# Attention exponentials over three key tiles instead of two, in an encoder block on eight cores

## The chip, the cores and the metric

The kernel runs on the 8 cores of one Trainium2 chip. Each core computes one element of the batch, with no exchange between cores. The time is the device time of the slowest core, in microseconds (us).

## What is computed

One encoder layer over x of 2048 positions by 1024 channels, cut to what matters:

```python
h = rms_norm(x) * (1 + scale_m) + shift_m
q_a, kv_a, k_rope, conv_in, gate_logits = split(h @ w_in)
q = rms_norm(q_a) @ w_q_up            # 8 heads of 64 + 32 (rotated)
kv = rms_norm(kv_a) @ w_kv_up         # per head 64 keys, 64 values
p = softmax(q @ k.T / sqrt(96))       # 8 heads, 2048 x 2048
y_a = (p @ v) @ w_attn_o
y_b = silu(layer_norm(depthwise_conv(glu(conv_in)))) @ w_conv_out
x = x + gate_m * ((sigmoid(gA) * y_a + sigmoid(gB) * y_b) @ w_out)
x = x + gate_f * swiglu(rms_norm(x) * (1 + scale_f) + shift_f)
out = rms_norm(x)
```

## The kernel before

Everything is held transposed, channels on partitions. The 2048 positions are four groups of 512 (GT, NG). A **front** stage norms the input, projects it and convolves; an **attention** stage follows, and a **late** stage has gates, output projections and the feed-forward part. The planner (`plan`, `front_order`) writes out one order for the whole kernel; each engine walks through the same list and runs its share of every entry, so each engine's queue is in the order of the list, and semaphores alone tie the engines. A semaphore pair for each of the eight PSUM banks (`fl`, `fr`) says full and free; `begin` makes TensorE wait until the bank's last user has freed it.

**Attention.** There are 32 heads to work through (8 heads for each of four groups of 512 queries), and for each 16 key tiles of 128 keys. A step takes two key tiles, so a head is 8 steps and the stage 256. In a step TensorE makes two score tiles (`S_pair`, L942) of 128 keys by 512 queries in two banks. ScalarE takes the exponential of both in one instruction (L1126) and writes bf16 into one of three buffers `pT`. TensorE multiplies them with the values (`PV_pair`, L960), whose other 64 columns are ones, so that the sum of the exponentials comes out beside the result. Banks 0 to 3 hold scores in two pairs in turn, banks 4 and 5 the value sums of even and odd heads, and banks 6 and 7 (FILL) other work in turn. The list puts the scores of step n+2 ahead of the values of step n; scores of step n+2 wait for exponential n, the values of step n too. After a head's last values VectorE takes a reciprocal (L1377) and multiplies (L1379).

**Fillers.** Other work is put into the list of attention between scores and values, at places given by step: projections of query heads (`qh`: two matmuls, L847, then the rotation on VectorE, L1252), eight blocks of modulation columns (`mods`: 32 narrow matmuls, L819, an addition on VectorE, L1175, their weights loaded by POOL, L740), and the layer norm of the convolution, in eight pairs (`zn`: subtract L1347, multiply L1349, scale and shift L1352, one behind the other on VectorE; `zt`: a Tanh on ScalarE, L1138, five steps later; `zy`: L1356 on VectorE, two steps later). Four of the pairs take their Tanh in attention, four after it. Behind the second exponential ScalarE also runs two operations for the layer norm's scale (L1129, L1131).

**Late stage.** Its matmul groups (`lin`, L814) take banks in the order LAST, 6 and 7 first. For banks under 6 `begin` waits for all exponentials, for 4 and 5 also for the last products. The first groups are a gate (`ga`, eight matmuls) and the attention output (`wao`, four).

Of the kernel before, what the change touches and what calls it, by code (L numbers as in the profile page):

```python
# [13 lines left out]
S = 2048  # L14
# [27 lines left out]
NPT = 3  # L42
FILL = (6, 7)
SIDE = (1, 3, 5)
LAST = (6, 7, 0, 1, 2, 3, 4, 5)
LATE = ("ga", "gb", "wao", "wco", "wo", "g", "u", "d", "st1", "st2")


class Table:
# [55 lines left out]
    def late_weight(self, label):  # L105
# [3 lines left out]
        if n >= NP:  # L109
            freed = ends[n - NP]  # L110
        elif n < NW:
            freed = [x for i, x in enumerate(self.rings["w"]) if i % NW == n][-1]
        else:
            freed = ("pv", 64 * NG)
# [6 lines left out]
def front_order(t):  # L121
# [169 lines left out]
    for k in range(16):  # L291
# [5 lines left out]
        if k == 0:  # L297
            out(("qst", 3), 7)
# [5 lines left out]
        elif k < 5:  # L304
            small("kn", 3, (k - 1,), 6 + k % 2)
        elif k < 9:
            small("v", 3, (k - 5,), 6 + k % 2)
        if k == 2:
            do("dg", 0, (14, 15))
        if k in (10, 11):  # L310
            out(("qh", 0, k - 10), k - 4)
# [6 lines left out]
def cst(t, k):  # L318
    if k == 0:
        t.use(("cm",), 4)  # L320
        t.use(("cq",), 5)
# [4 lines left out]
def plan():  # L326
# [57 lines left out]
    def late_tile(label):  # L384
        n = t.ring("p", label, NTP)
        if n < NTP:
            freed = ("zsl", 4) if n < 2 else ("ao", NH * NG) if n == 2 else t.free(("qh", NG - 1, NH - 1))
# [82 lines left out]
    fills["n"] = 0  # L470
    at = {}
    for hd in range(2, NH):
        at.setdefault(8 * hd - 12, []).append(("qh", 0, hd))
    for g in range(1, NG):
        for hd in range(NH):
            at.setdefault(64 * g - 64 + 8 * hd + 10, []).append(("qh", g, hd))
    for i, n in enumerate((84, 100, 116, 132, 148, 168, 200, 232)):
        at.setdefault(n, []).append(("mods", i + 1))
    for j in range(8):
        for kind, n in (("zn", 3), ("zt", 8), ("zy", 10))[0:3 if j < 4 else 1]:  # L480
            at.setdefault(n + 13 * j, []).append((kind, j))
# [38 lines left out]
def build_nc():  # L520
# [67 lines left out]
    pT = [U3[:, 8192:9216], U3[:, 9216:10240], xha[:, 0:1024]]  # L588
# [13 lines left out]
    sqa = sb("sqa", [128, NSQ * GT], BF16)  # L602
    sq = [sqa[:, i * GT:(i + 1) * GT] for i in range(NSQ)]
# [27 lines left out]
    def gcol(g):  # L631
# [10 lines left out]
                "S", "exp", "pv", "rc", "ao", "tg", "mt", "wdm", "fx", "fy", "xg", "rsp", "oe"])  # L642

    with contextlib.ExitStack() as stack:
# [143 lines left out]
        def _(e):  # L788
# [36 lines left out]
            def conv_st(k):  # L825
# [102 lines left out]
            def S_pair(g, n):  # L928
                N = 64 * g + n
                hd, kp = n // 8, n % 8  # L930
                if kp == 0:
                    need(T.free(("qh", g, hd)))
                if N == 0:
                    e.wait_ge(s["krd"], 32 * NG)
                if N < 2:
                    for b in (2 * N, 2 * N + 1):
                        need(T.free(T.before[b]))
                else:
                    e.wait_ge(s["exp"], N - 1)
                for i in range(2):  # L940
                    kt = 2 * kp + i
# [576 lines left out]
```

## Time and profile before

| what | value |
|---|---|
| median of 3 runs | 1200.68 us (1200.41 to 1201.1) |
| span of the profiled execution, slowest core (core 6) | 1199.2 us |
| spans of the eight cores | 1194.6 to 1199.2 us |
| mean granted TensorE clock of the cores | 0.987 to 0.990 |
| TensorE busy | 1107.9 us, 92% |
| VectorE busy | 581.7 us, 49% |
| ScalarE busy | 544.3 us, 45% |
| GpSimd busy | 177.9 us, 15% |

The profile is one execution; its span runs from the first to the last instruction of the slowest core, and no other time of that execution is given. A row of the timeline has the start and the duration, then the engine, the line of the kernel, the operation and the tiles, output first; "x2" are two instructions merged. In brackets stands the idle time before it and who ended it. PE is TensorE, DVE VectorE, ACT ScalarE. Matmul rows include the pipeline's length, so one of 512 columns shows 0.38 us where the next starts 0.22 later.

### The profile page before, as it was taken

To read this page: it belongs to the slowest core of one execution; us is meant where nothing else is said; L and a number is where in the kernel's file an instruction comes from. 1 tells how busy PE (TensorE), PEld (TensorE's weight loads), DVE (VectorE), ACT (ScalarE), POOL (GpSimd) and SP (SyncE) were. 2 spreads that over 40 slices of the span, in tenths; PEclk is the share of its full clock that TensorE was granted. 3 is DMA by queue.
4 is the path that set the end of the run, shared out by engine and by line. 5 is a ranking of instruction groups with operands and counts; after the bars stand their busy time and mean duration, and the time that the engine had idled before them with its cause. 6 is when DMAs were issued, how large, how long until landed. Compare 5 with 4: busy or idle time off the path is not lost.

```text
span 1199.2 us, 17400 instructions; the slowest of 8 cores (1194.6 to 1199.2 us)
## 1 busy us (share of the span) xinstructions
PE 1107.9 (92%) x5205; PEld 480.2 (40%) x5308; DVE 581.7 (49%) x723; ACT 544.3 (45%) x713; POOL 177.9 (15%) x331
## 2 busy tenths in 40 slices
PE   1498899899999999999989999999999989999995
PEld 0243344333443333444434444444444434444442
DVE  5627864798855655445444334112734543433113
ACT  1556375999999998322731111113222721111112
POOL 1116410000110001221111111111111111111101
PEclk9999999999999999999989999999999989999998
DMA  9985130001432222996545455455994556555524
GB/s 168 173 196 106 27 61 9 10 18 19 71 60 47 36 36 28 154 203 109 71 57 84 71 79 74 64 81 91 204 199 73 71 71 80 79 71 73 73 31 140
DMA packets 69317, 100.98 MB, mean 84 GB/s; under 512 B 20976, under 2 KB 28656, under 8 KB 69232
## 3 DMA queue, kind: packets, MB, share of 16 engines
q0 software_dynamic: 41024, 68.99, 39.1%
q1 hardware_dynamic: 27776, 30.10, 9.9%
q8 instruction: 50, 0.82, 0.3%
q10 hardware_dynamic: 432, 0.79, 0.2%
q14 instruction: 35, 0.29, 0.1%
HBM read 153.21 MB, written 8.39 MB: 135 GB/s over the span
## 4 chain that ended last, share of the span: by engine, by line
PE 84%; ACT 6%; DMA 4%; issue 3%; DVE 2%; POOL 0%; POOLq 0%; ACTq 0%; DVEq 0%; SPq 0%
PE psb L1017 24%; PE psb L814 20%; PE psb L1030 13%; PE psb L942 9%; PE psb L960 8%; PE psb L877 4%; DMA KV<-w_ada_c 3%; PE psb L921 3%; ACT U L1126 2%; PE psb L971 1%; ACT xha L1126 1%; PE psb L847 1%; DMA U<-x_t 1%; DVE hT L1261 1%; ACT U L1145 1%
## 5 line engine op out<-in xcount | busy, mean ns | idle before, releaser
L1126 ACT ACTIVATE U<-psb 128x1024 bf16<-128x1024 f32 x171 | 169.6, 1021 | 10.2 <-PE psb L942 9.3
L1017 PE MATMUL psb<-U,KV 128*128 128x512 bf16 x691 | 160.9, 387 | 11.5 <-ACT U L1145 10.5
L942 PE MATMUL psb<-U,KV 128*128 128x512 bf16 x500 | 149.0, 377 | 9.2 <-ACT xha L1126 4.0
L1062 ACT ACTIVATE tt<-psb 128x512 f32<-128x512 f32 x93 | 55.5, 597 | 209.9 <-PE psb L1017 117.3
L1377 DVE RECIPROCAL tt<-psb 64x512 f32<-64x512 f32 x32 | 107.4, 3355 | 76.7 <-PE psb L960 76.3
L1399 DVE SCALAR_TENSOR_TENSOR U<-psb,small,U 128x512 f32<-128x512 f32 x64 | 48.0, 751 | 152.3 <-PE psb L1030 125.8
L1017 PEld LDWEIGHTS psb<-U,KV 128*128 128x128 bf16 x704 | 69.7, 99 | 100.7 <-issue 22.2
L960 PE MATMUL psb<-U,KV 128*128 128x512 bf16 x333 | 99.6, 378 | 0.9 <-ACT U L1126 0.4
L1017 PE MATMUL psb<-U,wr 128*128 128x512 bf16 x439 | 97.4, 379 | 0.5
L1126 ACT ACTIVATE xha<-psb 128x1024 bf16<-128x1024 f32 x85 | 86.8, 1021 | 4.0 <-PE psb L942 3.8
L1062 ACT ACTIVATE wq<-psb 128x512 f32<-128x512 f32 x50 | 29.8, 596 | 111.5 <-PE psb L1017 72.6
L1155 ACT ACTIVATE U<-U 128x512 bf16<-128x512 f32 x32 | 20.1, 629 | 132.6 <-DVE U L1399 132.6
L942 PEld LDWEIGHTS psb<-U,KV 128*128 128x128 bf16 x512 | 37.7, 96 | 99.4 <-issue 82.3
L1030 PE MATMUL psb<-KV 128*128 128x512 bf16 x344 | 76.7, 379 | 0.4
L1419 DVE SCALAR_TENSOR_TENSOR tt<-tt,psb 128x512 f32<-128x512 f32 x45 | 31.0, 688 | 83.5 <-ACT tt L1062 83.5
L877 PE MATMUL psb<-hT,U 128*128 128x512 bf16 x251 | 62.1, 402 | 4.8 <-DVE hT L1268 4.1
L1017 PEld LDWEIGHTS psb<-U,wr 128*128 128x128 bf16 x448 | 43.8, 98 | 52.9
L814 PE MATMUL psb<-hT,wr 128*128 128x512 bf16 x253 | 59.8, 379 | 2.1 <-DVE U L1281 1.8
L814 PE MATMUL psb<-hT,KV 128*128 128x512 bf16 x249 | 59.5, 379 | 0.4
L1017 PE MATMUL psb<-U,cs 128*128 128x512 bf16 x250 | 57.0, 381 | 0.3
L740 POOL DMA_DIRECT2D wr<-w_ada_c x32 | 17.1, 546 | 253.5 <-PE psb L819 123.9
L814 PE MATMUL psb<-U,KV 128*128 128x512 bf16 x220 | 53.7, 379 | 0.2
(185 smaller groups left out, 1438.7 us busy)
## 6 DMA issues: line engine op xcount, KB each, us to landing
KV<-w_gu_c POOLq DMA_DIRECT2D x44, 256.0 KB, 4.4
U<-x_t SPq DMA_DIRECT2D x32, 256.0 KB, 8.1
wr<-w_ada_c POOLq DMA_DIRECT2D x32, 256.0 KB, 5.9
U<-x_t SPq DMA_DIRECT2D x16, 512.0 KB, 17.2
out<-U SPq DMA_DIRECT2D x29, 256.0 KB, 5.2
wr<-w_gu_c POOLq DMA_DIRECT2D x28, 256.0 KB, 4.7
KV<-w_ada_c POOLq DMA_DIRECT2D x4, 1024.0 KB, 31.2
KV<-w_gate_c POOLq DMA_DIRECT2D x16, 256.0 KB, 7.2
```

The lines of the kernel that those rows point to most:

```text
L814: i = e.matmul(bank(b), w[:, k, :], rhs[k], start=(k == 0), stop=(k == nk - 1))
L877: m = e.matmul(bank(b), win9[:, i, k, :], hT[:, k, gcol(g)], start=(k == 0), stop=(k == 7))
L921: m = e.matmul(bank(b), dg[k][:, d * 128:(d + 1) * 128], zP[:, k, d:d + 512], start=(d == 0), stop=(d == 8))
L942: m = e.matmul(bank(2 * (N % 2) + i), kT[:, hd, kt * 128:(kt + 1) * 128], qT[:, hd, :], start=True, stop=True)
L960: m = e.matmul(bank(4 + hd % 2), v_and_ones(kt, hd), pT[N % NPT][:, i * 512:(i + 1) * 512], start=(kt == 0), stop=(kt == 15))
L1017: m = e.matmul(bank(b), w[:, k, :], m2T[:, k, hcol(g)], start=(k == 0), stop=(k == 7))
L1030: m = e.matmul(bank(b), w[:, k % 8, :], actT[:, k, hcol(g)], start=(k == 0), stop=(k == NFF - 1))
L1062: e.activation(out=tiles[i], in_=bank(T.bank[label][0]), func=AF.Tanh, scale=0.5).then_inc(s[sem], 1)
L1126: e.activation(out=pT[N % NPT], in_=PSB[N % 2][:, :], func=AF.Exp, scale=ATTN_SCALE).then_inc(s["exp"], 1)
L1377: e.reciprocal(out=rec[o, :], in_=b[dn, lo:lo + 512]).then_inc(s["rc"], 1)
L1399: e.scalar_tensor_tensor(out=x1[:, c, hcol(g)], in0=bank(T.bank[label][0]), scalar=ghT[:, col:col + 1], in1=x1[:, c, hcol(g)], op0=ALU.mul ...
L1419: e.scalar_tensor_tensor(out=tp[i], in0=tp[i], scalar=1.0, in1=bank(T.bank[label][0]), op0=ALU.add, op1=ALU.mult).then_inc(done(label), 1)
```

## The change

A step takes three key tiles. The 512 tiles of the whole stage are numbered through, so a step may hold tiles of two heads; there are 171 steps, the last of two tiles. Scores take banks 0 to 5, three and three; the whole PSUM is one tensor, so that one exponential reads three banks. The `pT` buffers are 1536 columns wide. The value sums take banks 6 and 7 in turn, under a label of their own (`pvh`), and a filler in head n takes bank 7 - n % 2, the one that this head's values don't use. Fillers are placed by head and key tile: the projection for head n+2 at key tile 11 of head n, modulation blocks at key tile 12 of heads 15, 17 to 29, and the layer norm's parts are entries of their own, one at key tile 4 and one at 13 of heads 1 to 14, each Tanh one key tile behind the third part of its pair. The products' own semaphore is gone; banks under 6 wait for the exponentials alone in the late stage. In the front, banks 4 and 5 change places with 6 and 7. The core of the diff:

```diff
@@ -40,10 +40,17 @@
 NSQ = 4
 NXH = 3
 NPT = 3
+NKT = 16 * NH * NG
+NTR = (NKT + 2) // 3
 FILL = (6, 7)
 SIDE = (1, 3, 5)
 LAST = (6, 7, 0, 1, 2, 3, 4, 5)
 LATE = ("ga", "gb", "wao", "wco", "wo", "g", "u", "d", "st1", "st2")
+
+
+def tiles_of(n):
+
+    return range(3 * n, min(3 * n + 3, NKT))
 
 
 class Table:
...
@@ -69,7 +76,7 @@
 
     def use(self, label, b):
 
-        full = 0 if label[0] == "mods" else self.up("fl%d" % b)[1]
+        full = 0 if label[0] in ("mods", "pvh") else self.up("fl%d" % b)[1]
         self.bank[label] = (b, self.up("fr%d" % b)[1], full)
         self.latest[b] = label
 
...
@@ -384,7 +391,7 @@
     def late_tile(label):
         n = t.ring("p", label, NTP)
         if n < NTP:
-            freed = ("zsl", 4) if n < 2 else ("ao", NH * NG) if n == 2 else t.free(("qh", NG - 1, NH - 1))
+            freed = ("zsl", 4) if n < 2 else t.free(("pvh", NH * NG - 1)) if n == 2 else t.free(("qh", NG - 1, NH - 1))
             t.tile[("p", label)] = (n, freed)
         return n
 
...
@@ -467,24 +474,34 @@
     t.before = {b: t.latest[b] for b in range(6)}
     t.order.append(("S", 0, 0))
     t.order.append(("S", 0, 1))
-    fills["n"] = 0
     at = {}
+
+    def put(head, kt, label):
+        at.setdefault((16 * head + kt) // 3, []).append((head, label))
+
+    parts = [("zn", j, i) for j in range(8) for i in range(3)]
+    for j in range(4):
+        parts.insert(parts.index(("zn", j + 1, 0)) + 1, ("zy", j))
+    for i, part in enumerate(parts):
+        put(1 + i // 2, 4 if i % 2 == 0 else 13, part)
+        if part[0] == "zn" and part[1] < 4 and part[2] == 2:
+            put(1 + i // 2, 5 if i % 2 == 0 else 14, ("zt", part[1]))
     for hd in range(2, NH):
-        at.setdefault(8 * hd - 12, []).append(("qh", 0, hd))
+        put(hd - 2, 11, ("qh", 0, hd))
     for g in range(1, NG):
         for hd in range(NH):
-            at.setdefault(64 * g - 64 + 8 * hd + 10, []).append(("qh", g, hd))
-    for i, n in enumerate((84, 100, 116, 132, 148, 168, 200, 232)):
-        at.setdefault(n, []).append(("mods", i + 1))
-    for j in range(8):
-        for kind, n in (("zn", 3), ("zt", 8), ("zy", 10))[0:3 if j < 4 else 1]:
-            at.setdefault(n + 13 * j, []).append((kind, j))
-    for n in range(64 * NG):
-        if n + 2 < 64 * NG:
-            t.order.append(("S", (n + 2) // 64, (n + 2) % 64))
-        for label in at.get(n, []):
-            atom(label, FILL)
-        t.order.append(("PV", n // 64, n % 64))
+            put(8 * g + hd - 2, 11, ("qh", g, hd))
+    for i in range(8):
+        put(15 + 2 * i, 12, ("mods", i + 1))
+    for n in range(NTR):
+        if n + 2 < NTR:
+            t.order.append(("S", 0, n + 2))
+        for head, label in at.get(n, []):
+            atom(label, (7 - head % 2,))
+        for j in tiles_of(n):
+            if j % 16 == 0:
+                t.use(("pvh", j // 16), 6 + j // 16 % 2)
+        t.order.append(("PV", 0, n))
     fills["n"] = 0
     last_stage(0)
     last_stage(1)
...
@@ -600,6 +616,7 @@
     rec = tt[2]
     tp = list(tt) + [wqt.bitcast(F32)[:, i * GT:(i + 1) * GT] for i in range(2)] + [qat.bitcast(F32)[:, :]]
     sqa = sb("sqa", [128, NSQ * GT], BF16)
+    pT = [U3[:, 8192:9728], xha[:, 0:1536], sqa[:, 0:1536]]
     sq = [sqa[:, i * GT:(i + 1) * GT] for i in range(NSQ)]
     rs0 = sb("rs", [128, GT], F32)
     rs = [rs0[:, :], sqa.bitcast(F32)[:, 0:GT]]
...
@@ -619,10 +636,10 @@
     qans[1] = wrs[3][:, :].rearrange("p (k n) -> p k n", k=2)
     rsx = [rs0[:, :], reck, rs0[:, :], wrs[3].bitcast(F32)[:, :]]
 
-    PSB = [nc.alloc_psum_tensor("psb%d" % i, [128, 1024], F32) for i in range(4)]
+    PSB = nc.alloc_psum_tensor("psb", [128, 4096], F32)
 
     def bank(b, r0=0, r1=128, n=512):
-        return PSB[b // 2][r0:r1, (b % 2) * 512:(b % 2) * 512 + n]
+        return PSB[r0:r1, b * 512:b * 512 + n]
 
     def hcol(g):
 
...
@@ -795,9 +812,7 @@
                 b, n, _ = T.bank[label]
                 if label[0] in LATE and b < 6:
 
-                    e.wait_ge(s["exp"], 64 * NG)
-                    if b > 3:
-                        e.wait_ge(s["ao"], 8 * NG - 5 + b)
+                    e.wait_ge(s["exp"], NTR)
                 if n > 1:
                     e.wait_ge(s["fr%d" % b], n - 1)
                 return b, s["fl%d" % b]
...
@@ -925,40 +940,34 @@
                 elif kind == "qh":
                     q_head(label)
 
-            def S_pair(g, n):
-                N = 64 * g + n
-                hd, kp = n // 8, n % 8
-                if kp == 0:
-                    need(T.free(("qh", g, hd)))
-                if N == 0:
+            def S_tiles(n):
+                for j in tiles_of(n):
+                    if j % 16 == 0:
+                        need(T.free(("qh", j // 128, j // 16 % NH)))
+                if n == 0:
                     e.wait_ge(s["krd"], 32 * NG)
-                if N < 2:
-                    for b in (2 * N, 2 * N + 1):
+                if n < 2:
+                    for b in range(3 * n, 3 * n + 3):
                         need(T.free(T.before[b]))
                 else:
-                    e.wait_ge(s["exp"], N - 1)
-                for i in range(2):
-                    kt = 2 * kp + i
-                    m = e.matmul(bank(2 * (N % 2) + i), kT[:, hd, kt * 128:(kt + 1) * 128], qT[:, hd, :], start=True, stop=True)
+                    e.wait_ge(s["exp"], n - 1)
+                for j in tiles_of(n):
+                    hd, kt = j // 16 % NH, j % 16
+                    m = e.matmul(bank(3 * (n % 2) + j - 3 * n), kT[:, hd, kt * 128:(kt + 1) * 128], qT[:, hd, :], start=True, stop=True)
                 m.then_inc(s["S"], 1)
 
             def v_and_ones(kt, hd):
                 at = VA + (kt * 4 + hd // 2) * 192 + 64 * (hd % 2)
                 return KV[:, at:at + 128]
 
-            def PV_pair(g, n):
-                N = 64 * g + n
-                hd, kp = n // 8, n % 8
-                if kp == 0:
-                    if 8 * g + hd >= 2:
-                        e.wait_ge(s["ao"], 8 * g + hd - 1)
-                    else:
-                        need(T.free(T.before[4 + hd]))
-                e.wait_ge(s["exp"], N + 1)
-                for i in range(2):
-                    kt = 2 * kp + i
-                    m = e.matmul(bank(4 + hd % 2), v_and_ones(kt, hd), pT[N % NPT][:, i * 512:(i + 1) * 512], start=(kt == 0), stop=(kt == 15))
-                m.then_inc(s["pv"], 1)
+            def PV_tiles(n):
+                e.wait_ge(s["exp"], n + 1)
+                for j in tiles_of(n):
+                    H, kt, i = j // 16, j % 16, j - 3 * n
+                    if kt == 0:
+                        begin(("pvh", H))
+                    e.matmul(bank(6 + H % 2), v_and_ones(kt, H % NH), pT[n % NPT][:, i * 512:(i + 1) * 512], start=(kt == 0),
+                             stop=(kt == 15)).then_inc(s["pv"], 1)
 
             def sums(label, lo, hi):
 
...
@@ -989,7 +998,8 @@
                     lin(label, weight((kind, g // 2, label[2])), h(g))
                 elif kind == "wao":
                     if label[2] == 0:
-                        e.wait_ge(s["ao"], 8 * g + 8)
+                        need(T.free(("pvh", 8 * g + 6)))
+                        need(T.free(("pvh", 8 * g + 7)))
                     lin(label, weight(("wab" if g >= 2 else "wa", g // 2, label[2])), [aoT[:, g, i, :] for i in range(4)])
                 elif kind == "wco":
                     if g == 0 and label[2] == 0:
...
@@ -1119,11 +1129,13 @@
             for label in T.order:
                 kind, g = label[0], label[1]
                 if kind == "S":
-                    N = 64 * g + label[2]
+                    N = label[2]
+                    w = 512 * len(tiles_of(N))
                     e.wait_ge(s["S"], N + 1)
                     if N >= NPT:
-                        e.wait_ge(s["pv"], N - NPT + 1)
-                    e.activation(out=pT[N % NPT], in_=PSB[N % 2][:, :], func=AF.Exp, scale=ATTN_SCALE).then_inc(s["exp"], 1)
+                        e.wait_ge(s["pv"], 3 * (N - NPT + 1))
+                    e.activation(out=pT[N % NPT][:, 0:w], in_=PSB[:, 1536 * (N % 2):1536 * (N % 2) + w], func=AF.Exp,
+                                 scale=ATTN_SCALE).then_inc(s["exp"], 1)
                     if N == 1:
                         need(T.free(("cq",)))
                         e.activation(out=crs, in_=crs, func=AF.Ln).then_inc(s["cvr"], 1)
...
@@ -1331,24 +1343,27 @@
                     q_rope(label)
             need(T.full(("cm",)))
             need(T.full(("cq",)))
-            e.tensor_copy(out=cmean, in_=bank(4)).then_inc(s["fr4"], 1)
+            e.tensor_copy(out=cmean, in_=bank(6)).then_inc(s["fr6"], 1)
             need(T.free(("cm",)))
             e.tensor_tensor(out=cm2, in0=cmean, in1=cmean, op=ALU.mult).then_inc(s["m2"], 1)
             e.wait_ge(s["m2"], 1)
-            e.scalar_tensor_tensor(out=crs, in0=bank(5), scalar=EPS_LN, in1=cm2, op0=ALU.add, op1=ALU.subtract).then_inc(s["fr5"], 1)
+            e.scalar_tensor_tensor(out=crs, in0=bank(7), scalar=EPS_LN, in1=cm2, op0=ALU.add, op1=ALU.subtract).then_inc(s["fr7"], 1)
 
             for label in T.order:
                 kind, g = label[0], label[1]
                 if kind == "zn":
                     pair = zc[:, 2 * g:2 * g + 2, :]
-                    if g == 0:
-                        e.wait_ge(s["cvr"], 2)
-                        e.wait_ge(s["hv"], 1)
-                    e.tensor_tensor(out=pair, in0=pair, in1=twice(8192), op=ALU.subtract).then_inc(s["zsub"], 1)
-                    e.wait_ge(s["zsub"], g + 1)
-                    e.tensor_tensor(out=pair, in0=pair, in1=twice(8704), op=ALU.mult).then_inc(s["zmul"], 1)
-                    e.wait_ge(s["zmul"], g + 1)
-                    for k in (2 * g, 2 * g + 1):
+                    if label[2] == 0:
+                        if g == 0:
+                            e.wait_ge(s["cvr"], 2)
+                            e.wait_ge(s["hv"], 1)
+                        e.tensor_tensor(out=pair, in0=pair, in1=twice(8192), op=ALU.subtract).then_inc(s["zsub"], 1)
+                    if label[2] == 1:
+                        e.wait_ge(s["zsub"], g + 1)
+                        e.tensor_tensor(out=pair, in0=pair, in1=twice(8704), op=ALU.mult).then_inc(s["zmul"], 1)
+                    if label[2] == 2:
+                        e.wait_ge(s["zmul"], g + 1)
+                    for k in (2 * g, 2 * g + 1) if label[2] == 2 else ():
                         e.tensor_scalar(out=zc[:, k, :], in0=zc[:, k, :], scalar1=vecs[:, V_GLN + k:V_GLN + k + 1],
                                         scalar2=vecs[:, V_BLN + k:V_BLN + k + 1], op0=ALU.mult, op1=ALU.add).then_inc(s["zm"], 1)
                 elif kind == "zy":
...
@@ -1365,18 +1380,16 @@
                         gate(1)
                 elif kind == "qh":
                     q_rope(label)
-                elif kind == "PV" and label[2] % 8 == 7:
-                    hd = label[2] // 8
-                    H = 8 * g + hd
+                elif kind == "PV" and any(j % 16 == 15 for j in tiles_of(label[2])):
+                    H = tiles_of(label[2])[0] // 16
+                    hd, b = H % NH, 6 + H % 2
                     o, dn = (slice(0, 64), slice(64, 128)) if hd % 2 == 0 else (slice(64, 128), slice(0, 64))
-                    e.wait_ge(s["pv"], 8 * H + 8)
+                    e.wait_ge(s["pv"], 16 * H + 16)
                     if H:
-                        e.wait_ge(s["ao"], H)
-                    b = PSB[2]
-                    lo = 512 * (hd % 2)
-                    e.reciprocal(out=rec[o, :], in_=b[dn, lo:lo + 512]).then_inc(s["rc"], 1)
+                        need(T.free(("pvh", H - 1)))
+                    e.reciprocal(out=rec[o, :], in_=bank(b)[dn, :]).then_inc(s["rc"], 1)
                     e.wait_ge(s["rc"], H + 1)
-                    e.tensor_tensor(out=aoT[o, g, hd // 2, :], in0=b[o, lo:lo + 512], in1=rec[o, :], op=ALU.mult).then_inc(s["ao"], 1)
+                    e.tensor_tensor(out=aoT[o, H // NH, hd // 2, :], in0=bank(b)[o, :], in1=rec[o, :], op=ALU.mult).then_inc(s["fr%d" % b], 1)
                 elif kind in ("wao", "wco"):
                     first = ("ga" if kind == "wao" else "gb",) + label[1:]
                     need(T.full(label))
```

## Rows read from the trace of the kernel before

**Rows 1.** The page: the chain that ended last, share of the span by line

```profile
PE psb L1017 24%; PE psb L814 20%; PE psb L1030 13%; PE psb L942 9%; PE psb L960 8%; PE psb L877 4%; DMA KV<-w_ada_c 3%; PE psb L921 3%; ACT U L1126 2%; PE psb L971 1%; ACT xha L1126 1%; PE psb L847 1%; DMA U<-x_t 1%; DVE hT L1261 1%; ACT U L1145 1%
```

**Rows 2.** Timeline of a stretch of attention alone: start us, us, instruction

```profile
455.39 1.02 ACT L1126 ACTIVATE U<-psb 128x1024 bf16<-128x1024 f32 x1 [0.64 <-PE psb L942]
...
456.31 1.02 ACT L1126 ACTIVATE xha<-psb 128x1024 bf16<-128x1024 f32 x1
...
456.56 0.59 PE L942 MATMUL psb<-U,KV 128*128 128x512 bf16 x2
...
457.31 1.94 ACT L1126 ACTIVATE U<-psb 128x1024 bf16<-128x1024 f32 x2
```

**Rows 3.** Timeline, VectorE: reciprocals late in attention

```profile
445.62 3.35 DVE L1377 RECIPROCAL tt<-psb 64x512 f32<-64x512 f32 x1 [3.50 <-PE psb L960]
...
453.27 3.36 DVE L1377 RECIPROCAL tt<-psb 64x512 f32<-64x512 f32 x1 [3.50 <-PE psb L960]
...
461.58 3.35 DVE L1377 RECIPROCAL tt<-psb 64x512 f32<-64x512 f32 x1 [3.82 <-PE psb L960]
```

**Rows 4.** Timeline, VectorE: reciprocals in the middle of attention

```profile
389.34 3.36 DVE L1377 RECIPROCAL tt<-psb 64x512 f32<-64x512 f32 x1 [3.07 <-PE psb L960]
...
397.90 3.35 DVE L1377 RECIPROCAL tt<-psb 64x512 f32<-64x512 f32 x1 [3.21 <-PE psb L960]
...
405.84 3.36 DVE L1377 RECIPROCAL tt<-psb 64x512 f32<-64x512 f32 x1 [3.07 <-PE psb L960]
```

**Rows 5.** Timeline, ScalarE: start of attention, and the first two Tanh

```profile
209.51 1.94 ACT L1126 ACTIVATE U<-psb 128x1024 bf16<-128x1024 f32 x2 [1.41 <-PE psb L942]
...
212.59 1.01 ACT L1126 ACTIVATE xha<-psb 128x1024 bf16<-128x1024 f32 x1
...
221.56 1.28 ACT L1138 ACT_TABLE_LOAD   x1
...
238.28 1.06 ACT L1138 ACTIVATE tt<-U 128x1024 f32<-128x1024 f32 x1 [0.92 <-DVE U L1352]
239.25 1.92 ACT L1126 ACTIVATE U<-psb 128x1024 bf16<-128x1024 f32 x2
```

**Rows 6.** Timeline, TensorE: a query-head projection, and the value matmuls behind it

```profile
408.18 0.59 PE L847 MATMUL psb<-U,wq 128*128 128x512 bf16 x2
...
408.61 0.59 PE L960 MATMUL psb<-U,KV 128*128 128x512 bf16 x2
```

**Rows 7.** Timeline, TensorE: a modulation block, and the value matmuls behind it

```profile
352.31 0.94 PE L819 MATMUL psb<-small,wr 128*128 128x1 bf16 x32
...
353.12 0.59 PE L960 MATMUL psb<-U,KV 128*128 128x512 bf16 x2
```

**Rows 8.** Timeline around the end of attention

```profile
475.68 0.59 PE L960 MATMUL psb<-U,KV 128*128 128x512 bf16 x2 [0.41 <-ACT U L1126]
...
476.45 3.35 DVE L1377 RECIPROCAL tt<-psb 64x512 f32<-64x512 f32 x1 [3.07 <-PE psb L960]
...
477.83 1.03 PE L814 MATMUL psb<-U,wr 128*128 128x512 bf16 x3
...
479.90 0.69 DVE L1379 TENSOR_TENSOR U<-psb,tt 64x512 bf16<-64x512 f32 x1
```

**Rows 9.** The page's groups: a Tanh of 512 columns (us, mean ns)

```profile
L1062 ACT ACTIVATE tt<-psb 128x512 f32<-128x512 f32 x93 | 55.5, 597 | 209.9 <-PE psb L1017 117.3
```

**Rows 10.** Timeline, VectorE: layer-norm multiply and the pair behind it

```profile
235.80 1.23 DVE L1349 TENSOR_TENSOR U<-U 128x1024 f32<-128x1024 f32 x1
237.13 1.00 DVE L1352 TENSOR_SCALAR U<-U,small 128x512 f32<-128x512 f32 x2
```

**Rows 11.** Timeline: a projection's matmuls and its rotation

```profile
226.31 0.59 PE L847 MATMUL psb<-qan,wq 128*128 128x512 bf16 x2
...
227.01 0.69 DVE L1252 TENSOR_TENSOR U<-psb,cs 128x512 bf16<-128x512 f32 x1 [1.15 <-PE psb L847]
```

**Rows 12.** Groups of 350 to 620 us: a table load that waited

```profile
L1062 ACT ACT_TABLE_LOAD x2 | 2.6, 1283 | 1.3 <-PE psb L1017 1.3
```

More of the change, by code:

```diff
@@ L113, in late_weight @@
         else:
-            freed = ("pv", 64 * NG)
+            freed = ("pv", NKT)
         self.slot[label] = (n % NP, self.up("wm%d" % (n % NP), 16), freed)
@@ L297, in front_order @@
         if k == 0:
-            out(("qst", 3), 7)
+            out(("qst", 3), 5)
             t.mark(("rq", 3), "rs")
@@ L304, in front_order @@
         elif k < 5:
-            small("kn", 3, (k - 1,), 6 + k % 2)
+            small("kn", 3, (k - 1,), 4 + k % 2)
         elif k < 9:
-            small("v", 3, (k - 5,), 6 + k % 2)
+            small("v", 3, (k - 5,), 4 + k % 2)
         if k == 2:
@@ L310, in front_order @@
         if k in (10, 11):
-            out(("qh", 0, k - 10), k - 4)
+            out(("qh", 0, k - 10), k - 6)
     cst(t, 14)
@@ L319, in cst @@
     if k == 0:
-        t.use(("cm",), 4)
-        t.use(("cq",), 5)
+        t.use(("cm",), 6)
+        t.use(("cq",), 7)
     t.front.append(("cst", k))
@@ L587, in build_nc @@
     xh = [xha[:, i * GT:(i + 1) * GT] for i in range(NXH)]
-    pT = [U3[:, 8192:9216], U3[:, 9216:10240], xha[:, 0:1024]]
     cs = sb("cs", [128, S], BF16)
@@ L641, in build_nc @@
                 "dg", "cst", "cvr", "zsub", "zmul", "zm", "zt", "zsl", "zsd", "m2", "hv",
-                "S", "exp", "pv", "rc", "ao", "tg", "mt", "wdm", "fx", "fy", "xg", "rsp", "oe"])
+                "S", "exp", "pv", "rc", "tg", "mt", "wdm", "fx", "fy", "xg", "rsp", "oe"])
     with contextlib.ExitStack() as stack:
@@ L830, in conv_st @@
                 e.wait_ge(s["xh"], 32 + k + 1)
-                m = e.matmul(bank(4), blk[:, :], xh[(32 + k) % NXH], start=(k == 0), stop=(k == 15))
+                m = e.matmul(bank(6), blk[:, :], xh[(32 + k) % NXH], start=(k == 0), stop=(k == 15))
                 if k == 15:
-                    m.then_inc(s["fl4"], 1)
+                    m.then_inc(s["fl6"], 1)
                 need(T.at[("sq", ("cv", k))])
-                e.matmul(bank(5), blk[:, :], sqt(("cv", k)), start=(k == 0),
-                         stop=(k == 15)).then_inc(s["fl5"] if k == 15 else s["cst"], 1)
+                e.matmul(bank(7), blk[:, :], sqt(("cv", k)), start=(k == 0),
+                         stop=(k == 15)).then_inc(s["fl7"] if k == 15 else s["cst"], 1)
             def q_head(label):
@@ L977, in _ @@
                 if kind == "S":
-                    S_pair(g, label[2])
+                    S_tiles(label[2])
                 elif kind == "PV":
-                    PV_pair(g, label[2])
+                    PV_tiles(label[2])
                 elif kind == "mods":
@@ L1136, in _ @@
                     if g >= 4:
-                        e.wait_ge(s["pv"], 64 * NG)
+                        e.wait_ge(s["pv"], NKT)
                     e.activation(out=tz[g // 4], in_=zc[:, 2 * g:2 * g + 2, :], func=AF.Tanh).then_inc(s["zt"], 1)
```

## The prediction

> **What bounds the kernel now.** I read the chain of waits first: TensorE holds most of it, and inside attention the chain passes between the score matmuls (L942), the value matmuls (L960) and the exponential (L1126) [rows 1]. So nothing there is hidden: what the exponentials and the matmuls do to each other sets the end of attention, and after it TensorE runs on.
>
> Then the timeline of a stretch with nothing else in it [rows 2]. One exponential over two key tiles takes 1.02 us, the next starts 0.92 behind it (0.10 is overlap), but the one after that only 1.00 later. That is the loop through two score buffers: exponential 1.02, 0.15 until TensorE starts, two score matmuls 0.59, 0.15 until the exponential starts, 1.91 for two steps, 0.956 each. ScalarE could do 0.92, and TensorE has 4 x 0.216 = 0.86 of work in it [rows 6].
>
> The reciprocals mark the heads. Without other TensorE work a head of 8 steps takes 7.65; with a query-head projection 7.94, so this costs 0.29; a modulation block alone costs 0.66 (8.31), beside a projection 0.62 (8.56) [rows 3, 4]. ScalarE's other work adds whole: the two operations behind the second exponential make 2.16 of a pitch of 0.92 (1.24), the table load 1.28, each of four Tanh 0.96, one wait of Tanh for VectorE 0.92 [rows 5].
>
> Check of this account: first exponential 209.5, 255 pitches of 0.956 (243.8), then 1.02 + 0.15 + 0.59 to the last value matmul: 455.1. Extras: 30 projections 8.7, 8 modulation blocks 5.1, 1.24, 1.28, 3.8, 0.92: 21.0. Sum 476.1; the trace has 475.68 + 0.59 = 476.27 [rows 8]. It is good enough to cost the change with.
>
> **The pitch.** 512 score tiles in 256 exponentials become 171 (170 of three tiles, one of two). No row shows one of 1536 columns. From 512 to 1024 columns an instruction grows from 0.597 to 1.021, so 0.424 for a tile [rows 2, 9]. I take 0.92 + 0.425 = 1.345 for a pitch, 1.45 for a duration. Bounds: 1.34, and 1.38 if nothing is saved (1.5 x 0.92). The new buffer loop is 1.45 + 0.15 + 0.81 (three matmuls) + 0.15 = 2.56 for two steps, under 2 x 1.345 = 2.69, so ScalarE, not the loop, now sets an undisturbed pitch, with 0.14 to spare; TensorE has 6 x 0.216 = 1.29 in a step. First exponential 0.22 later, at 209.7; 170 x 1.345 = 228.7; 1.02 + 0.15 + 0.59: 440.1 against 455.1, **15.0 less**.
>
> **The projections**, 0.43 each: score matmuls 0.65, projection 0.43, value matmuls 0.65 make 1.73 until the next scores start; less 1.345 and the spare 0.14 leaves 0.24. The same sum on the old step (1.29 - 0.956 = 0.34) is 0.05 above the measured 0.29, so I take 0.20. Bounds 0.1 and 0.3. Four of the 30 fall two steps behind a Tanh, where TensorE waits anyway: nothing, or 0.2 if that cover is gone. Eight share a head with a modulation block. 18 x 0.20 = 3.6.
>
> **Modulation blocks** (0.81 of TensorE [rows 7]) move to heads 15, 17 ... 29, key tile 12, in the bank that the projection of key tile 11 has just taken. So they wait for VectorE's rotation (L1252) of it. In heads 15, 21 and 27 the projection is one step earlier: 1.73 + 1.29 + 0.81 - 2.69 - 0.14 = 1.0, say 0.95 each. In heads 17, 19, 23, 25 and 29 both fall in one step: the matmuls end 0.59 after their start, 0.11 later VectorE starts, 0.69 for it [rows 11], 0.10 back: 1.49 in place of 0.43. Behind the waiting block stand the value matmuls, and behind them the scores ScalarE needs: 0.65 + 1.49 + 0.81 + 0.65 - 1.345 - 0.14 = 2.11, say 2.06 each. Sum 13.2. Bounds: 8 if the wait isn't felt, 15.
>
> **Tanh** (four, in heads 2, 4, 6, 8) moves from five pairs behind its input to the same step. Counted from the issue of the previous head's last value matmul, 476.11 in rows 8: the reciprocal starts 0.34 later, it and the product end at 4.48, the third layer-norm part takes 1.00 [rows 10], hand-over 0.1: about 5.55. ScalarE is through the exponential before the Tanh at about 4.05 (2 steps of 1.345 to the step of key tile 5, 2 more until that exponential is through, less 0.9 to 1.3 for where the head began within a step). **1.5 x 4 = 6.0 of new waiting** against 0.92. Bounds 2 and 8. The four Tanh stay 3.8. The table load stays 1.28: another one waited first and loaded behind the wait [rows 12].
>
> **VectorE.** The projections lose their own banks and take the one of the head before, free when its product is done: 4.48 + 0.1 after that head's last matmul. TensorE gets there at 4.73 to 5.16 (four steps less 0.22 to 0.65). Hidden by 0.15 to 0.6. A head's value matmuls in turn wait for the rotation of the projection before. In heads 1, 4, 7, 10, 13 a layer-norm part (1.23 [rows 10]) stands ahead of the rotation: 0.34 + 4.1 + 1.2 + 1.2 + 0.7 + 0.1 = 7.6 against 7.3 wanted, 0.2 to 0.3 each, head 4 covered by its Tanh: 0.9. VectorE's content of a head up to head 14 is 4.1 + 0.7 + 2 x 1.2 = 7.2 against 7.4 a head. It is just covered; bounds 0 and 5.
>
> Extras now: 1.24 + 1.28 + 3.8 + 6.0 + 3.6 + 13.2 + 0.9 = 30.0, end of attention 470.1, **6.2 less than 476.3**.
>
> **Behind attention.** The second late matmul group (wao, L814) used a free bank and started at 477.83. It now takes bank 7, where the last head was, and needs its product, which ends at 479.90 + 0.69 [rows 8]. With 0.1 to hand over TensorE starts it at 480.7: 2.9 lost, no cover, the queue is in order. The diff of the front only renames banks; counted nothing, since its bank waits are the same; up to 0.3 in the first scores. Weight loads (L740, on POOL's queue) of the late stage start when attention ends, as before, with more time; those of a modulation block still have two heads each.
>
> Sum: -6.2 + 2.9 = -3.3. The profiled execution has a span of 1199.2, the median is 1.5 above it: 1195.9 and **1197.4 us**. A measurement of this kernel can tell about 0.2% (2.4 us) from no change; the forecast is just beyond it.
>
> **The rivals.**
> *The wide exponential saves nothing per tile* (ends slower). Place: L1126 in every step. At 1.38 the pitch costs 170 x 0.035 = 6.0 more: +2.7, 1203.4. It decides from 1.36 (no gain) and from 1.38 (slower). For it: no row has a read of three banks. Against: the growth of 0.424 from one bank to two. Chance 0.1. The Trainium skill (ScalarE: Activation LUTs, What ACT_TABLE_LOAD costs) gives an ACTIVATE with immediates 186 ns + 0.833 ns a column, 93 of it overlapped: by its figures the pitch is an estimated 1.373 and the sum 1202.2. By the same rule the pitch of two tiles would be 0.946; the trace has 0.92, so it disagrees in the fixed part.
>
> *VectorE becomes the bound in heads 1 to 14.* If its work comes to 7.8 a head, its lag passes through the two bank waits to TensorE: 0.4 in ten heads without Tanh, 4 us: 1201.4. For it: 0.2 to spare a head is little, and hand-overs between its parts may cost more than I count. Against: each duration in the 7.2 is from a row. Chance 0.2.
>
> *The new waits don't bite.* If the Tanh waits (6.0) and the same-bank waits (5 x 1.1) are mostly absorbed, by VectorE reaching its parts earlier than I have it: -9 to -14, say 1190. For it: such waits are my reading of the order, no row has them. Against: the in-order queues. Chance 0.2.
>
> **How the numbers follow.** The forecast has 0.5, with its own range 1194 to 1200.5: about 0.3 of it beyond 2.4 us faster, 0.2 within. The third rival adds 0.2 to faster; the second 0.13 to same and 0.07 to slower; the first 0.1, to slower. Faster 0.5, same 0.33, slower 0.17. The range 1191.5 to 1203.5 takes the bounds of pitch, waits and lag, and leaves out the far half of the third rival and what is worse than the first.
>
> **What would show it.** L1126 1.45 long, 1.34 to 1.35 from start to start where undisturbed; three reciprocals without extras about 21.5 apart; Tanh idle 1.5 for VectorE's L1352 four times; TensorE idle 1.1 before L819 in five heads; 2.9 idle before the second late group, released by L1379. Wrong if the pitch is over 1.36, if TensorE stands before projections in heads 1 to 14, or if Tanh doesn't wait.

## The result, and the profile after

The changed kernel takes 1206.11 us (median of 4 runs) against 1200.55 of the kernel before on the same chip: ratio 1.0047, 95% interval 1.0032 to 1.0062. It is slower by 5.6 us where 3.3 us faster was forecast, outside the range.

Three stages, cut at the first score matmul and at the start of the last value matmul, show where; the table has the second and the third. The times behind attention are means of the eight cores; for attention of the changed kernel the table has the value of seven cores, which agree within 0.1.

| | before | after | forecast for after |
|---|---|---|---|
| attention | 267.1 | 266.8 | 260.9 |
| behind attention | 723.2 | 728.7 | 726.1 |

One core of the changed kernel took 268.2 for attention. In the profile of experiment 2, below, two cores are left out, whose granted clock was 0.81 over long stretches. The start of attention varies by up to 7 us between the cores of one run; the profiled spans of the slowest cores are 1199.2 and 1204.3. For core 6 of the changed kernel the two cuts stand in the lists of its score and value matmuls:

```profile
L956 PE MATMUL psb<-U,KV x512: 375/378/635, 206.4 to 470.9; 128*128 128x512 bf16 x171
L969 PE MATMUL psb<-sqa,KV x170: 376/379/634, 213.5 to 473.2; 128*128 128x512 bf16 x170
```

**The exponential** did what was forecast. From the lists of its instructions (duration ns min/median/max):

```profile
L1137 ACT ACTIVATE U<-psb x57: 1432/1451/1525, 207.3 to 469.1; 128x1536 bf16<-128x1536 f32 x57
```

Timeline of an undisturbed stretch, weight loads left out, to be held against [rows 2]:

```profile
464.01 0.81 PE L956 MATMUL psb<-U,KV 128*128 128x512 bf16 x3
464.65 0.81 PE L969 MATMUL psb<-xha,KV 128*128 128x512 bf16 x3
465.07 1.49 ACT L1137 ACTIVATE U<-psb 128x1536 bf16<-128x1536 f32 x1
465.35 0.81 PE L956 MATMUL psb<-U,KV 128*128 128x512 bf16 x3
466.00 0.81 PE L969 MATMUL psb<-sqa,KV 128*128 128x512 bf16 x3
466.40 1.50 ACT L1137 ACTIVATE xha<-psb 128x1536 bf16<-128x1536 f32 x1
466.70 0.81 PE L956 MATMUL psb<-U,KV 128*128 128x512 bf16 x3
```

Score matmuls start 1.34 and 1.35 apart, the forecast 1.345. ScalarE's starts are 1.33 apart but each row is a little longer than the one before, so its ends are 1.34 apart; read the pitch off TensorE here. The 1536 columns take 1.45.

**The Tanh** waits as forecast: 1.24 before the table load, and three more. The timeline, and two rows of the waits in attention (total us, times, longest):

```profile
228.22 1.45 ACT L1137 ACTIVATE sqa<-psb 128x1536 bf16<-128x1536 f32 x1
230.91 1.28 ACT L1150 ACT_TABLE_LOAD   x1 [1.24 <-DVE U L1367]
232.20 1.06 ACT L1150 ACTIVATE tt<-U 128x1024 f32<-128x1024 f32 x1
...
234.74 0.81 PE L956 MATMUL psb<-U,KV 128*128 128x512 bf16 x3 [3.04 <-ACT U L1137]
```

```profile
PE psb L834 <- DVE U L1264: 5.3, 5, 1.1
...
ACT tt L1150 <- DVE U L1367: 4.8, 3, 1.9
ACT xha L1137 <- PE psb L956: 4.1, 6, 2.2
ACT L1150 <- DVE U L1367: 1.2, 1, 1.2
```

4.8 + 1.2 = 6.0 of idle time before the four Tanh, and 5 x 1.06 before five modulation blocks: both totals are what the prediction had. The last line of the timeline is the part that it had not followed further: TensorE sits idle for 3.04 us meanwhile. On core 3 the score and value matmuls behind that gap read

```profile
230.73 1.05 PE L956 MATMUL psb<-U,KV 128*128 128x512 bf16 x3 [3.05 <-ACT U L1137]
231.58 1.48 PE L969 MATMUL psb<-U,KV 128*128 128x512 bf16 x3
...
232.86 1.48 PE L956 MATMUL psb<-U,KV 128*128 128x512 bf16 x3
```

1.48 for three in place of 0.81: TensorE at 1.2 instead of 2.4 GHz. The rows of busy time by stretch give the granted clock of core 3 as 0.83 from 230 to 240 us; the kernel before has 1.00 throughout attention. Core 6, whose timeline stands above, is the one core of the eight that kept the full clock behind this gap: its matmuls show 0.81.

**A modulation block** in one step with its projection, to be held against [rows 7]:

```profile
355.46 0.59 PE L862 MATMUL psb<-U,wq 128*128 128x512 bf16 x2
357.11 0.94 PE L834 MATMUL psb<-small,wr 128*128 128x1 bf16 x32 [1.05 <-DVE U L1264]
357.91 0.81 PE L969 MATMUL psb<-xha,KV 128*128 128x512 bf16 x3
```

**Behind attention**, to be held against [rows 8]:

```profile
473.42 1.89 PE L829 MATMUL psb<-hT,wr 128*128 128x512 bf16 x8
...
478.05 1.39 PE L829 MATMUL psb<-U,wr 128*128 128x512 bf16 x4 [2.75 <-DVE U L1392]
479.23 3.25 PE L829 MATMUL psb<-hT,wr 128*128 128x512 bf16 x8
...
482.32 1.03 PE L829 MATMUL psb<-U,wr 128*128 128x512 bf16 x4
```

The second group stands 2.75 us before the last head's bank (2.9 forecast), and then it and the third take 4.27 where such a pair takes 2.59: half clock again, 1.7 us more. Seven of the eight cores show it; core 0 waits as long and keeps its clock.

### The profile page after: what moved, and what is told of

Same layout as the page of the kernel before. It is cut to its first block, busy times and chain, and to the rows that moved or that the text cites. A ratio compares the mean times of both kernels' runs of the same rounds, so it can differ in the third digit from the quotient of the medians.

```text
span 1204.3 us, 16990 instructions; the slowest of 8 cores (1196.1 to 1204.3 us)
## 1 busy us (share of the span) xinstructions
PE 1107.7 (92%) x5308; PEld 485.9 (40%) x5308; DVE 581.7 (48%) x723; ACT 531.8 (44%) x628; POOL 177.1 (15%) x331
## 4 chain that ended last, share of the span: by engine, by line
PE 86%; DVE 4%; ACT 3%; issue 3%; DMA 2%; SPq 1%; POOLq 0%; DVEq 0%; POOL 0%; ACTq 0%
PE psb L1027 24%; PE psb L829 20%; PE psb L1040 13%; PE psb L956 9%; PE psb L969 9%; PE psb L892 5%; PE psb L936 3%; DMA U<-x_t 2%; PE psb L980 1%; PE psb L862 1%; DVE tt L1390 1%; PE psb L834 1%; ACT U L1157 1%; DVE hT L1273 1%; DVE xha L1420 0%
## 5 line engine op out<-in xcount | busy, mean ns | idle before, releaser
L1027 PE MATMUL psb<-U,KV 128*128 128x512 bf16 x704 | 160.4, 386 | 11.1 <-ACT U L1157 10.9
L956 PE MATMUL psb<-U,KV 128*128 128x512 bf16 x512 | 138.7, 380 | 11.5 <-ACT U L1137 6.2
L1027 PEld LDWEIGHTS psb<-U,KV 128*128 128x128 bf16 x704 | 69.6, 99 | 100.7 <-issue 22.1
L1137 ACT ACTIVATE U<-psb 128x1536 bf16<-128x1536 f32 x57 | 83.3, 1461 | 9.5 <-PE psb L956 8.8
L1137 ACT ACTIVATE sqa<-psb 128x1536 bf16<-128x1536 f32 (+1 forms) x57 | 83.0, 1456 | 7.3 <-PE psb L956 6.8
L1137 ACT ACTIVATE xha<-psb 128x1536 bf16<-128x1536 f32 x57 | 83.4, 1463 | 4.6 <-PE psb L956 4.1
L956 PEld LDWEIGHTS psb<-U,KV 128*128 128x128 bf16 x512 | 43.7, 97 | 82.4 <-issue 49.0
L829 PE MATMUL psb<-U,KV 128*128 128x512 bf16 x224 | 54.2, 379 | 0.0
```

The lines of the kernel that those rows point to most:

```text
L829: i = e.matmul(bank(b), w[:, k, :], rhs[k], start=(k == 0), stop=(k == nk - 1))
L956: m = e.matmul(bank(3 * (n % 2) + j - 3 * n), kT[:, hd, kt * 128:(kt + 1) * 128], qT[:, hd, :], start=True, stop=True)
L1027: m = e.matmul(bank(b), w[:, k, :], m2T[:, k, hcol(g)], start=(k == 0), stop=(k == 7))
L1137: e.activation(out=pT[N % NPT][:, 0:w], in_=PSB[:, 1536 * (N % 2):1536 * (N % 2) + w], func=AF.Exp, scale=ATTN_SCALE).then_inc(s["exp"], 1)
```

## The experiments

The first three take one part each of this reading, the fourth all three together. Theory A in them is the account above.

### 1. The last head's bank comes last

```diff
-LAST = (6, 7, 0, 1, 2, 3, 4, 5)
+LAST = (6, 0, 1, 2, 3, 4, 5, 7)
```

> The changed kernel with one edit: the late groups take the banks in the order 6, 0, 1, 2, 3, 4, 5, 7, so that the second group no longer takes the last head's bank. Theory A (the second late group waits 2.75 us for the last head's product, and behind that idle time TensorE runs at half clock for about 3 us, 2.6 more): the stage behind attention 5.4 us shorter than the changed kernel's 728.7 (mean of the cores), no TensorE idle time before the second late group, attention still 266.8, time 1206.1 - 5.4 = 1200.7, about the kernel before. Rival B (the bank wait alone, the slower clock there would come anyway): 2.8 shorter, 1203.3, and the first late groups still show about 0.4 us between matmul starts. Rival C (the late stage is longer for another reason, such as weights that land later): no shorter, 1206.

Measured: ratio to the kernel before 1.0006 (0.9997 to 1.0015), so 4.9 us less than the changed kernel. Attention 266.8 on seven cores, 268.2 on one; behind it 722.6, 6.1 less. TensorE passes from one group to the next:

```profile
474.70 1.89 PE L829 MATMUL psb<-hT,wr 128*128 128x512 bf16 x8
476.43 1.03 PE L829 MATMUL psb<-U,wr 128*128 128x512 bf16 x4
477.29 1.89 PE L829 MATMUL psb<-hT,wr 128*128 128x512 bf16 x8
```

Theory A; B and C fall. Its price of the slow clock, 2.6, was too high, though: the rows above show 1.7, on seven cores of eight. With the wait that makes 4.2 of the 6.1, and what the rest is comes under what stays open. This one bank was worth more than the whole gain that was forecast.

### 2. Modulation blocks two key tiles later

```diff
-        put(15 + 2 * i, 12, ("mods", i + 1))
+        put(15 + 2 * i, 14, ("mods", i + 1))
```

> The changed kernel with one edit: the modulation blocks go in at key tile 14 instead of 12, so never in the step of the projection whose bank they take. Theory A (in five heads they wait 1.06 us for the rotation in VectorE, in TensorE's queue ahead of the value matmuls): no TensorE idle time before these matmuls, attention 266.8 - 5 x 1.1 = 261.3, time 1200.6. Rival D (the wait is absorbed, since ScalarE has exponentials to do meanwhile): attention within 1 us of 266.8, time 1206.

Measured: ratio 0.9983 (0.9972 to 0.9995), 7.7 us less than the changed kernel. Attention 260.9 on the cores with one loss of clock, 5.9 less, and no wait of L834 for L1264 is left. Theory A. The rest of the 7.7 lies behind attention (726.1 on six cores), where this edit changes nothing in the order. Part of it is the clock: the second late group waits as long as before, but none of the eight cores loses its clock behind the wait. On core 6:

```profile
470.89 1.02 PE L829 MATMUL psb<-U,wr 128*128 128x512 bf16 x4 [2.75 <-DVE U L1392]
471.75 1.89 PE L829 MATMUL psb<-hT,wr 128*128 128x512 bf16 x8
```

So a gap of the same length brings the slow clock in one kernel and not in another.

### 3. Each Tanh five key tiles later

```diff
-            put(1 + i // 2, 5 if i % 2 == 0 else 14, ("zt", part[1]))
+            put(1 + i // 2, 10, ("zt", part[1]))
```

> The changed kernel with one edit: each of the four Tanh in attention goes in at key tile 10 of its head instead of 5, when VectorE has its input ready. Theory A (ScalarE waits 1.2 to 1.9 us before each, 6.0 together, with nothing to cover it): no idle time before the Tanh, attention 266.8 - 6.0 + up to 1 for projections that lose the cover of the wait, so 260.8 to 261.8, time about 1200.6. Rival D (VectorE is the bound in heads 1 to 14 and the wait only shows up elsewhere, as TensorE before projections or value matmuls): attention within 2 us of 266.8, time 1204 to 1206.

Measured: ratio 0.9971 (0.9958 to 0.9983). Attention 258.8: 8.0 less, all four waits gone, and the waits of TensorE did not grow. Theory A in kind, but it promised 5 to 6. The extra 2 are what experiment 9 is about.

### 4. The three edits together

> The changed kernel with the three edits together (bank order behind attention, modulation blocks at key tile 14, Tanh at key tile 10). Theory A (the three-tile exponential itself gains about 15 us over the two-tile one, and the three waits ate it): attention 266.8 - 5.5 - 5.5 = 255.8, late stage 723.3, time 1206.1 - 16.4 = 1189.7, which is 11 under the kernel before. Rival E (the wide exponential gains nothing, the account of pitches is wrong): not under 1198.

Measured: 1185.5 us, ratio 0.9883 (0.9869 to 0.9897), 1.2% under the kernel before. Attention 252.9, which is the changed kernel's less 5.9 and 8.0: the two add up exactly. Behind attention 722.8. Rival E falls. It is 4.2 below the 1189.7 of theory A: 2.9 of this in attention, where 5.5 and 5.5 were expected, and 0.5 behind it. Most of what is left is the kernel before, which by the ratio ran in 1199.5 here against 1200.55.

### 5. Projections one key tile later

```diff
-        put(hd - 2, 11, ("qh", 0, hd))
+        put(hd - 2, 12, ("qh", 0, hd))
...
-            put(8 * g + hd - 2, 11, ("qh", g, hd))
+            put(8 * g + hd - 2, 12, ("qh", g, hd))
...
-        put(15 + 2 * i, 14, ("mods", i + 1))
+        put(15 + 2 * i, 15, ("mods", i + 1))
```

> The kernel of the three edits together, with the projections at key tile 12 instead of 11 and the modulation blocks at 15 instead of 14 (one step apart, as before). Theory A2 (in heads whose number leaves 0 or 2 on division by 3 the projection stands before the bank that the head before has not given back, 0.13 to 0.25 us each, since the hand-over from VectorE to TensorE takes 0.33 and not 0.1): no such gap before L862, attention 252.9 - 2 to 3 = 250 to 251, time about 1183. Rival G (the gap is in the shadow of ScalarE, or the later modulation blocks now hold up the next head's value matmuls by as much): attention 252 to 254, time 1185 to 1187.

Measured: ratio 0.9880 (0.9865 to 0.9895), 1185.43 us. Attention 252.1, 0.8 less. In the changed kernel a projection in such a head, here head 12, had stood behind the product of the head before:

```profile
315.83 0.69 DVE L1392 TENSOR_TENSOR U<-psb,tt 64x512 bf16<-64x512 f32 x1
...
315.98 0.81 PE L956 MATMUL psb<-U,KV 128*128 128x512 bf16 x3
...
316.88 0.59 PE L862 MATMUL psb<-wr,wq 128*128 128x512 bf16 x2
```

The scores hand over at 316.63, the product ends at 316.52, the projection starts at 316.88: 0.25 lost, 0.36 after the product and not 0.1. That gap is gone, but it was worth 0.8 in all, not 2 to 3: rival G. Three heads with a projection each (12 to 14) went from 22.53 to 22.30 from reciprocal to reciprocal. G's second half is there too: three value matmuls now wait for VectorE's addition of a modulation block, 0.5 in all.

### 6. The three edits with steps of two key tiles

All places by head and key tile stay; only the width goes back (the scores in banks 0 to 3, 256 steps).

```diff
-NTR = (NKT + 2) // 3
+NTR = NKT // 2
...
-    return range(3 * n, min(3 * n + 3, NKT))
+    return range(2 * n, 2 * n + 2)
...
-        at.setdefault((16 * head + kt) // 3, []).append((head, label))
+        at.setdefault((16 * head + kt) // 2, []).append((head, label))
```

> The kernel of the three edits together, with steps of two key tiles instead of three: exponentials of 1024 columns, scores in banks 0 to 3, 256 steps, all else in the same place by head and key tile. Theory A (the pitch: 255 x 0.956 against 170 x 1.345): attention 252.9 + 15.0 = 268, within 2, late stage unchanged at 722.5, time 1185.5 + 15 = 1200.5, the kernel before. Rival F (the 14 us that the three edits have over the kernel before come from spreading the layer norm and moving the fillers, and the width gives little): attention under 258, time under 1191.

Measured: 1200.09 us, ratio 1.0002 (0.9994 to 1.0011). Attention 265.5 on five cores and 266.9 on three, behind it 723.3. The exponentials are back at the old pitch (0.92 and 0.99 in turn):

```profile
460.78 1.02 ACT L1137 ACTIVATE U<-psb 128x1024 bf16<-128x1024 f32 x1
461.77 1.02 ACT L1137 ACTIVATE xha<-psb 128x1024 bf16<-128x1024 f32 x1
462.69 1.02 ACT L1137 ACTIVATE sqa<-psb 128x1024 bf16<-128x1024 f32 x1
```

Theory A, though at the lower edge of its 268 within 2: the mean of the eight cores is 266.0, and the three longer ones lost their clock once, behind a gap of 2.01 at the first Tanh. The width alone, with what each filler costs beside it, is worth 265.5 - 252.9 = 12.6 us in attention, and 14.3 in the time by the two ratios. Rival F falls: fillers so placed, with steps of two, give the old kernel's time.

### 7. The bank wait in the kernel before

```diff
-LAST = (6, 7, 0, 1, 2, 3, 4, 5)
+LAST = (6, 5, 7, 0, 1, 2, 3, 4)
```

> The kernel before with one edit: the late groups take the banks in the order 6, 5, 7, 0, 1, 2, 3, 4, so that the second group takes bank 5, the last head's. Nothing else of the change is in it. Theory A (idle time of 2.75 us, and TensorE at half clock for some 3 us behind it): attention 267.1, late stage 723.2 + 5.4 = 728.6, time 1200 + 5.4 = 1205.5. Rival B (2.8 alone): 1202.8.

Measured: ratio 1.0046 (1.0034 to 1.0059), +5.5 us. Attention 267.1, behind it 727.5, 4.3 more. On core 2:

```profile
478.77 0.76 PE L814 MATMUL psb<-U,wr 128*128 128x512 bf16 x2 [2.85 <-DVE U L1379]
...
480.18 3.04 PE L814 MATMUL psb<-hT,wr 128*128 128x512 bf16 x8
```

Theory A in kind: the same two costs in a kernel that has nothing else of the change, on all eight cores. The 4.3 are 2.85 of idle time and 1.4 of slow clock, where 2.6 were expected for the clock.

### 8. The last head's bank third

```diff
-LAST = (6, 7, 0, 1, 2, 3, 4, 5)
+LAST = (6, 0, 7, 1, 2, 3, 4, 5)
```

> The changed kernel with the late groups taking the banks in the order 6, 0, 7, 1, 2, 3, 4, 5: the third group, not the second, takes the last head's bank, so TensorE gets there 0.86 us later. If the idle time alone counts: 1.9 idle, late stage 728.7 - 0.9 = 727.8, half clock behind it as before. If the shorter idle time no longer brings the half clock: late stage 722.4 + 1.9 = 724.3, time 1206.1 - 4.4 = 1201.7.

Measured: ratio 1.0025 (1.0016 to 1.0034). Behind attention 725.3.

```profile
479.30 1.89 PE L829 MATMUL psb<-hT,wr 128*128 128x512 bf16 x8 [1.88 <-DVE U L1392]
481.02 1.03 PE L829 MATMUL psb<-U,wr 128*128 128x512 bf16 x4
```

All eight cores wait 1.88, and none is slow behind it. So the second reading, with 725.3 where it had 724.3: arriving 0.86 later saved 3.4 on the stage, since it also saved the clock. That the shorter gap is the reason is likely and not shown, since in experiment 2 gaps of 2.74 didn't bring the slow clock either. (In attention of the changed kernel a gap of 2.02 on one core and one of 2.13 on another did bring it.)

### 9. Only the first Tanh later

```diff
-            put(1 + i // 2, 5 if i % 2 == 0 else 14, ("zt", part[1]))
+            put(1 + i // 2, 10 if part[1] == 0 else 5, ("zt", part[1]))
```

> The changed kernel with one edit: only the first of the four Tanh, the one with the table load ahead of it, goes in at key tile 10 instead of 5; the other three stay at 5 and still wait. It was moved with the others before, and attention became 8.0 us shorter where 6.0 of idle time went. Theory H (the first stall leaves TensorE idle for 3.04 us, and half clock behind it costs another 1.37): attention 266.8 - 1.24 - 1.37 = 264.2, within 0.4, and no granted clock under 1.00 between 230 and 250 us. Rival I (the two missing microseconds lie in projections next to each of the four Tanh, 0.5 each): 266.8 - 1.24 - 0.5 = 265.1.

Measured: ratio 1.0023 (1.0014 to 1.0032). Attention is 264.0 to 264.1 on five cores and 265.4 to 265.5 on three. The stretch from 280 us of a core of either kind, core 0 and then core 3 (its length, the busy us of TensorE, its weight loads, VectorE, ScalarE and GpSimd, then granted clock, DMA share, GB/s):

```profile
280.00:290.00 10.00, 7.88 (x36) 3.05 (x35) 7.37 (x7) 8.49 (x8) 0.00 (x0) 1.00 0.06 13
```

```profile
280.00:290.00 10.00, 7.98 (x30) 3.08 (x29) 7.32 (x7) 7.79 (x6) 0.00 (x0) 0.83 0.00 0
```

Theory H. From 230 to 250 us the clock is 1.00 on every core. Three cores lost it once at a later Tanh instead, and these are the three that are 1.4 longer. The changed kernel had one such loss on seven cores and two on the one with 268.2. So one loss of clock costs 1.4 us of attention, and the 8.0 of experiment 3 are 6.0 of waiting, 1.4 of clock and 0.6 elsewhere.

## Why the prediction was wrong, point by point

Two steps failed. TensorE's clock behind the new waits stood in the sum at nothing and cost 1.4 in attention and 1.5 behind it, 2.9 in all. The projections and the modulation blocks were taken too cheap, by an estimated 4.6 together. About 1 us behind attention is not traced. With the clock alone put right the sum would have been 1200.3, no gain.

*The pitch*: right, 1.345, and the loop through the two buffers as given (2.56 with 0.14 to spare). Experiment 6 puts the gain at 12.6 to 14.3 where 15.0 was worked out. A projection costs 0.34 beside the wide step and 0.29 beside the narrow one, which for 30 of them is an estimated 1.5 of the difference. The Trainium skill (ScalarE: Activation LUTs, What ACT_TABLE_LOAD costs) would have 186 + 0.833 x 1536 = 1466 ns for the instruction and, less 93, a pitch of 1.373. The trace has 1.451 and 1.34: the part per column agrees (0.84 ns from 1024 to 1536 columns), the fixed part is again smaller. The first rival falls with it.

*Projections*, mis-sized: 0.20 was taken, 0.34 measured in three heads (22.53 less 16 pitches of 1.344, by three). The formula had given 0.24; I shaved it because it overshot the old rows by 0.05, and the new ones don't bear that out. The rest is the bank gap (experiment 5), which was costed as covered because TensorE was put 0.1 behind the product and not 0.36. 18 x 0.14 = 2.5, an estimate that gives all eighteen what three showed.

*Modulation blocks*: mechanism right, waits 1.06 where 1.06 was the new part (1.49 less 0.43). The price was 2.06 where a head of this kind is 9.23 - 6.94 = 2.29 over its steps, and 0.95 where it is 8.88 - 7.63 = 1.25: 5 x 0.23 + 3 x 0.30 = 2.1 more.

*Tanh*: the mechanism was right; that the sum hit 6.0 is partly luck. Its terms put ScalarE at 4.1 to 4.5 (5.38 less 0.9 to 1.3), not 4.05, so they give 1.1 to 1.5 for each wait, and 1.24, 1.39, 1.87 and 1.51 came. What failed is that the sum stopped at ScalarE. The wait, the table load and the Tanh together leave TensorE idle for 3.04 us, and the slow clock behind it costs 1.4. With the two items above that makes 6.0.

*VectorE's lag*, 0.9 in the sum, came as one wait of 0.2 before value matmuls, so 0.7 less. That leaves 5.3 of the 5.9 by which attention missed (266.8 against 260.9).

*Behind attention*, the stage's forecast missed by 2.6: the 2.9 of waiting was right (2.75), and the slow clock behind it, 1.7 on seven cores of eight and so 1.5, was left out. The rest, 1.2, is not traced.

*VectorE as the bound in heads 1 to 14* didn't come: in attention TensorE waited once for the rotation, 0.2 before value matmuls, and once for a product, 0.5 before a projection. *The new waits don't bite* fell in experiments 1 to 3. No case had what came, since none of them priced the clock: the pitch's 15.0 was set against 11.7 of listed costs, and 8.9 were missing (8.5 on the means of the stages).

What stays open. The stage behind attention, the cores that lost their clock directly behind the last head's wait, and what is left without the wait and 1.7 for each loss (means of the cores; six of them for experiment 2):

| kernel | wait | cores at 1.2 GHz behind it | stage | left |
|---|---|---|---|---|
| changed | 2.74 | 7 of 8 | 728.7 | 724.5 |
| experiment 3 | 2.74 | 8 of 8 | 727.6 | 723.2 |
| experiment 7 | 2.85 | 8 of 8 | 727.5 | 723.0 |
| experiment 9 | 2.74 | 4 of 8 | 726.5 | 722.9 |
| experiment 2 | 2.74 | 0 of 8 | 726.1 | 723.4 |
| experiment 8 | 1.88 | 0 of 8 | 725.3 | 723.4 |
| before, 1, 4, 5, 6 | none | | 722.6 to 723.6 | 722.6 to 723.6 |

The wait and the clock behind it account for every kernel but the changed one, which keeps 1 us more. The stage's later changes of the granted clock, around 590 to 620 and 940 to 970 us, fall differently from core to core; whether they are this 1 us was not tried. Nor is it shown what decides, between experiments 2 and 3, whether a wait of 2.74 brings the slow clock.

## What to carry to other kernels

When two engines are within a tenth of each other, widen the instruction of the slower one, but then walk every filler through the new order: here the width gave its 13 to 14 us, and three placements (a bank that another engine still reads, a projection and its neighbour in one bank, a function ahead of its input) took them back and more. Each was found as one row with its releaser, and each was mended by moving a number. And a wait of TensorE is to be priced twice: once for itself, and once more, as a risk, for the matmuls behind it at half clock. Here that second price was 1.4 to 1.7 us; it fell due behind 58 of the 72 waits of 2.7 us and over, and behind none of those under 1.95.

## What the runs showed of the hardware that was not expected

Gaps of over 1.8 us in TensorE's work, from the start of attention to the first late groups, in all eleven kernels, and behind how many of them the granted clock fell to the 1.2 GHz level:

| gap, us | where | clock fell |
|---|---|---|
| 3.04 | first Tanh with its table load: changed kernel, experiments 1, 2, 8 | 31 of 32 |
| 2.74 to 2.85 | last head's bank: changed kernel, experiments 2, 3, 7, 9 | 27 of 40 |
| 2.01 to 2.13 | later Tanh, and the first in experiment 6 | 14 of 80 |
| 1.82 to 1.92 | the rest of the Tanh, and the bank in experiment 8 | 0 of 120 |

The 27 of 40 are eight of eight in experiments 3 and 7, seven of eight in the changed kernel, four of eight in experiment 9 and none in experiment 2. So a longer gap brings the slow clock more often, and its length alone doesn't decide. Core 6 of the changed kernel kept its clock behind the gap of 3.04 and lost it 52 us later behind one of 2.02. Each loss cost 1.4 to 1.7 us.
